# Tokens by slot: from scatters through memory to products kept in SBUF

### What is the reference?

```python
counts = jnp.bincount(e_flat, length=N_EXPERTS)
padded = (counts + ROUTE_BLOCK - 1) // ROUTE_BLOCK * ROUTE_BLOCK
...
dest = pad_start[e_sorted] + (jnp.arange(n_assign) - count_start[e_sorted])
x_buf = jnp.zeros((n_blocks * ROUTE_BLOCK, D), h.dtype).at[dest].set(xf[tok_sorted])
...
def one_block(args):
    xb, e = args
    hid = jax.nn.silu(xb @ w_gate[e]) * (xb @ w_up[e])
    return hid @ w_down[e]
...
y = y_buf[dest] * gate_sorted[:, None].astype(h.dtype)
```

### What was edited?

`route` no longer scatters. VectorE splits each slot into its block (slot >> 7) and its row in the block (slot & 127), marks the block with the token's number (`in_block`) and the row with a one (`in_row`). For each tile of 128 tokens and each choice TensorE multiplies the two and sums all 32 products in one PSUM tile of 128 rows by 64 blocks, which VectorE copies to the SBUF tile `slot_tokens`. In `experts`, GpSimd copies a column of that tile in place of the load from DRAM. The loop that writes zeros moves: it stands after the loads for experts 2 to 15 and ahead of those for experts 16 to 31. The constants `c_iota` and `c_tokens` become wider or float, and `c_slot0` goes.

```diff
-        iota, before, ones = sb("iota", [P, 64]), sb("before", [P, P]), sb("ones_f", [P, P])
-        tokens = sb("token_ids", [P, TILES], I32)
+        iota, before, ones = sb("iota", [P, P]), sb("before", [P, P]), sb("ones_f", [P, P])
+        tokens = sb("token_ids", [P, TILES])
+
+        ROWS = TOP_K * TILES
+        slot_int, slot_part = sb("slot_int", [P, 2, ROWS], I32), sb("slot_part", [P, 2, ROWS])
+        in_block, in_row = sb("block_marked", [P, TOP_K, TILES, N_BLOCKS]), sb("row_marked", [P, ROWS, P])
...
+        by_slot = ps("slot_tokens_sum", [P, N_BLOCKS])
...
-                sp.dma_start(dr["slot_token"], dr["c_slot0"]).then_inc(cleared, 16)
...
-                dve.tensor_copy(dest[:, :, :], col[:, 0:TOP_K, :]).then_inc(marks["dest"], 1)
+                link(dve.tensor_copy(dest[:, :, :], col[:, 0:TOP_K, :]))
+
+                flat = lambda x: x.rearrange("p k t -> p (k t)")
+                link(ts(slot_int[:, 0, :], flat(dest[:, :, :]), 7, None, ALU.logical_shift_right))
+                own.mark(ts(slot_int[:, 1, :], flat(dest[:, :, :]), P - 1, None, ALU.bitwise_and))
+                own.wait()
+                link(dve.tensor_copy(slot_part[:, :, :], slot_int[:, :, :]))
+                marked = in_block[:, :, :, :].rearrange("p k t b -> p (k t) b")
+                link(tt(marked, slot_part[:, 0, :].unsqueeze(2).broadcast_to([P, ROWS, N_BLOCKS]),
+                        iota[:, 0:N_BLOCKS].unsqueeze(1).broadcast_to([P, ROWS, N_BLOCKS]), ALU.is_equal))
+                for k in range(TOP_K):
+                    own.mark(tt(in_block[:, k, :, :], in_block[:, k, :, :], along(tokens[:, :], N_BLOCKS), ALU.mult))
+                own.wait()
+                for k in range(TOP_K):
+                    half = slice(k * TILES, (k + 1) * TILES)
+                    tt(in_row[:, half, :], slot_part[:, 1, half].unsqueeze(2).broadcast_to([P, TILES, P]),
+                       iota[:, :].unsqueeze(1).broadcast_to([P, TILES, P]), ALU.is_equal).then_inc(marks["rows"], 1)
 
                 link(tt(cmp[:, :, :], incl[0:1, :].unsqueeze(1).broadcast_to([1, N_BLOCKS, N]),
                         iota[0:1, 0:N_BLOCKS].unsqueeze(2).broadcast_to([1, N_BLOCKS, N]), ALU.is_le))
...
+                dve.wait_ge(placed, 1)
+                link(dve.tensor_copy(slot_tokens[:, :], by_slot[:, :]))
...
-            @block.gpsimd
-            def _(pool):
-                pool.wait_ge(cleared, 16)
-                pool.wait_ge(marks["dest"], 1)
-                n = 0
-                for t in range(TILES):
-                    for k in range(TOP_K):
-                        if n >= 2:
-                            pool.wait_ge(scattered[n % 2], 16 * (n // 2))
-                        pool.indirect_dma_start(dr["slot_token"], bass.IndirectOffsetOnAxis(ap=dest[:, k, t:t + 1], axis=0),
-                                                tokens[:, t:t + 1], None).then_inc(scattered[n % 2], 16)
-                        n += 1
-                for x in range(2):
-                    pool.wait_ge(scattered[x], 16 * (n // 2))
+                for k in range(TOP_K):
+                    pe.wait_ge(marks["rows"], k + 1)
+                    for t in range(TILES):
+                        n = k * TILES + t
+                        ins = pe.matmul(by_slot[:, :], in_row[:, n, :], in_block[:, k, t, :], start=n == 0, stop=n == ROWS - 1)
+                ins.then_inc(placed, 1)
...
                 last = last_block(sp)
+                def load_pair(i):
+                    for j in range(2):
+                        freed = sp.value_load(table[0:1, BT_FREED, bass.ds(i * 2 + (j - 2), 1)], min_val=2, max_val=2 * N_BLOCKS + 2)
+                        for which, done in enumerate((gate_ready, up_ready, down_ready)):
+                            sp.wait_ge(done.sem, freed)
+                            weights.load(sp, which, i * 2 + j, j)
+
+                with sp.Fori(1, N_EXPERTS // 4) as i:
+                    load_pair(i)
                 sp.wait_ge(zeros_set, 1)
                 with sp.Fori(0, N_BLOCKS) as b:
                     with sp.If(b >= last + 1):
                         sp.dma_start(tile_rows(dr["y"], b).rearrange("p (a w) -> p a w", w=ZW),
                                      zeros[:, :].unsqueeze(1).broadcast_to([P, D_MODEL // ZW, ZW])).then_inc(zeroed, 16)
-                with sp.Fori(1, N_EXPERTS // 2) as i:
-                    for j in range(2):
-                        freed = sp.value_load(table[0:1, BT_FREED, bass.ds(i * 2 + (j - 2), 1)], min_val=2, max_val=2 * N_BLOCKS + 2)
-                        for which, done in enumerate((gate_ready, up_ready, down_ready)):
-                            sp.wait_ge(done.sem, freed)
-                            weights.load(sp, which, i * 2 + j, j)
+                with sp.Fori(N_EXPERTS // 4, N_EXPERTS // 2) as i:
+                    load_pair(i)
                 for landed in (weights.gate_in, weights.up_in, weights.down_in):
                     for j in range(2):
                         sp.wait_ge(landed[j], W_DMAS * (N_EXPERTS // 2))
@@ -2103,18 +2121,18 @@
 
             @block.gpsimd
             def _(pool):
-                def gather(b, j, k):
+                def gather(b, j):
 
                     if not early(b, 2):
                         pool.wait_ge(*turned.now(b - 2))
-                    pool.dma_start(ids[:, j, :], tile_rows(dr["slot_token"], b)).then_inc(ids_in[j], 16)
-                    pool.wait_ge(ids_in[j], k)
+                    pool.tensor_copy(ids[:, j, :], slot_tokens[:, at_block(b)]).then_inc(ids_ready.sem, 1)
+                    pool.wait_ge(*ids_ready.now(b))
                     pool.sem_inc(passed, 1)
                     pool.indirect_dma_start(rows[:, j, :], None, dr["h2"], bass.IndirectOffsetOnAxis(ap=ids[:, j, :], axis=0)).then_inc(gathered[j], 16)
 
                 for b in range(2):
-                    gather(b, b, 16)
-                block_loop(pool, last_block(pool), lambda b, j: gather(b + 1, 1 - j, of_parity(b + 1, 1 - j)))
+                    gather(b, b)
+                block_loop(pool, last_block(pool), lambda b, j: gather(b + 1, 1 - j))
...
-    dr["slot_token"] = nc.dram_tensor("scratch_slot_token", (SLOTS + P, 1), I32, kind="Internal").ap()
...
+            slot_tokens = sb("slot_tokens", [P, N_BLOCKS], I32)
...
-    out["c_iota"] = np.broadcast_to(np.arange(64, dtype=f), (P, 64)).copy()
-    out["c_slot0"] = np.zeros((SLOTS + P, 1), np.int32)
-    out["c_tokens"] = (np.arange(TILES)[None, :] * P + p[:, None]).astype(np.int32)
+    out["c_iota"] = np.broadcast_to(np.arange(P, dtype=f), (P, P)).copy()
+    out["c_tokens"] = (np.arange(TILES)[None, :] * P + p[:, None]).astype(f)
```

More of the change, by code:

```diff
@@ L1789, with route @@
 W_DMAS = 16
-def route(nc, top, dr, logits, dest, gate, table, weights):
+def route(nc, top, dr, logits, dest, gate, table, slot_tokens, weights):
     G, E, N = N_GROUPS, PER_GROUP, N_EXPERTS
@@ L1820, in route @@
         rank, tot = ps("rank_in_tile", [P, TILES, N]), ps("tile_totals", [P, TILES, N])
-        consts_in, cleared, chain, act_done, counted = sem("f_consts"), sem("f_cleared"), sem("f_dve"), sem("f_act"), sem("f_counted")
-        marks = {n: sem(f"f_{n}") for n in ("group_diff", "fine_diff", "counts", "dest")}
-        scattered = [sem(f"f_scattered{k}") for k in range(2)]
+        by_slot = ps("slot_tokens_sum", [P, N_BLOCKS])
+        consts_in, chain, act_done, counted = sem("f_consts"), sem("f_dve"), sem("f_act"), sem("f_counted")
+        marks = {n: sem(f"f_{n}") for n in ("group_diff", "fine_diff", "counts", "rows")}
+        placed = sem("f_placed")
         with nc.Block() as block:
@@ L2000, in load_second, with experts @@
                 self.load(sp, which, e, e)
-def experts(nc, top, dr, table, weights):
+def experts(nc, top, dr, table, slot_tokens, weights):
     PIECE = KD * FF // 2
@@ L2039, in experts @@
         sp_settled, act_settled = sem("g_sp_settled"), sem("g_act_settled")
-        ids_in, gathered, stored = ev("ids", 16), ev("gathered", 16), ev("stored", 16)
+        ids_ready, gathered, stored = ct("ids_ready"), ev("gathered", 16), ev("stored", 16)
         last_stored = ev("last_stored", 16)
@@ L2474, in build @@
                     with Stage(nc) as stage:
-                        route(nc, stage, dr, logits, dest, gate, table, weights)
+                        route(nc, stage, dr, logits, dest, gate, table, slot_tokens, weights)
                 if until > 6:
                     with Stage(nc) as stage:
-                        experts(nc, stage, dr, table, weights)
+                        experts(nc, stage, dr, table, slot_tokens, weights)
             if until > 7:
```

### What does the profiler show before the change?

One profiled execution on the slowest core, in us unless ns is written; L12 is line 12 of the kernel. 1 busy time (PEld: TensorE's weight loads), 2 busy tenths in 40 slices (PEclk: granted clock), 3 DMA queues, 4 the chain that ended last, 5 costly groups with the idle time before them and its releaser, 6 DMA issues. The chain is left out here.

```text
span 3575.4 us, 59046 instructions
## 1 busy us (share of the span) xinstructions
PE 3131.1 (88%) x19008; PEld 2697.2 (75%) x19008; DVE 2453.5 (69%) x3741; ACT 1946.2 (54%) x3348; POOL 547.1 (15%) x597
## 2 busy tenths in 40 slices
PE   7996999499999996999999999799179999999960
PEld 5774877399999995888888888688168888888850
DVE  4555655545554445888888888555379999999956
ACT  4433553233333334777777777322068888878843
POOL 1110000255554530000000000000311011101112
PEclk9998999699999997999999999899589999999985
DMA  4224122211112114000000000454376799968828
GB/s 156 99 100 134 59 71 83 90 60 59 59 62 79 65 36 107 16 18 12 15 18 16 14 9 7 167 186 163 108 254 240 271 351 397 348 246 323 311 97 314
DMA packets 283653, 466.71 MB, mean 131 GB/s; under 512 B 65413, under 2 KB 138117, under 8 KB 282522
## 3 DMA queue, kind: packets, MB, share of 16 engines
q1 hardware_dynamic: 256042, 375.76, 30.6%
q0 software_dynamic: 20736, 65.07, 5.0%
q10 hardware_dynamic: 6768, 24.64, 1.7%
HBM read 358.45 MB, written 107.00 MB: 130 GB/s over the span
## 5 line engine op out<-in xcount | busy, mean ns | idle before, releaser
L1430 DVE TENSOR_REDUCE row_max<-scores 128x1 f32<-128x512 f32 x512 | 351.2, 686 | 54.9 <-PE scores L1340 52.9
L1507 ACT ACTIVATE probs_T<-probs_turned 128x512 fp32r<-128x512 f32 x512 | 295.3, 613 | 163.7 <-PE probs_turned L1354 163.7
L1340 PE MATMUL scores<-kT,qT_tile 128*128 128x512 f32 x1024 | 357.7, 431 | 29.2 <-ACT probs L1499 27.8
L1441 DVE TENSOR_TENSOR probs_T<-probs_turned,probs_T 128x512 fp32r<-128x512 f32 x512 | 341.8, 684 | 35.1 <-ACT probs_T L1507 28.0
L1365 PE MATMUL pv<-probs_T,v_parts 128*128 128x256 f32 x2080 | 352.5, 292 | 0.0
L1499 ACT ACTIVATE probs<-scores,minus_max 128x512 f32<-128x512 f32 x512 | 344.5, 693 | 5.8 <-DVE minus_max L1436 5.8
L1354 PE MATMUL probs_turned<-ident_d,probs 128*128 128x128 f32 x2048 | 316.7, 277 | 7.4 <-DVE probs_T L1441 1.4
L1365 PEld LDWEIGHTS pv<-probs_T,v_parts 128*128 128x128 f32 x2080 | 293.6, 189 | 29.3 <-ACT o_by_channel L1516 10.6
L1354 PEld LDWEIGHTS probs_turned<-ident_d,probs 128*128 128x128 f32 x2048 | 239.1, 140 | 74.5 <-DVE probs_T L1441 39.2
L2208 DVE TENSOR_TENSOR w_piece_rest<-w_up_slots,w_piece_first 128x2048 fp32r<-128x2048 f32 x94 | 215.5, 2293 | 54.5 <-ACT w_piece_first L2129 54.5
L2129 ACT ACTIVATE w_piece_first<-w_gate_slots 128x2048 fp32r x94 | 180.9, 1924 | 122.5 <-issue 70.3
(11 more groups left out here) (438 smaller groups left out, 7639.7 us busy)
## 6 DMA issues: line engine op xcount, KB each, us to landing
w_gate_slots<-in_w_gate SPq DMA_DIRECT2D x32, 2048.0 KB, 13.2
w_up_slots<-in_w_up SPq DMA_DIRECT2D x32, 2048.0 KB, 16.0
w_down_slots<-in_w_down SPq DMA_DIRECT2D x32, 2048.0 KB, 9.7
scratch_y<-y_block ACTq DMA_DIRECT2D x47, 512.0 KB, 6.4
scratch_y<-zeros_g SPq DMA_DIRECT2D x17, 512.0 KB, 6.9
x_in<-in_x SPq DMA_DIRECT2D x16, 512.0 KB, 4.0
scratch_xT<-xT_tile POOLq DMA_DIRECT2D x16, 512.0 KB, 4.5
scratch_feat<-features SPq DMA_DIRECT2D x8, 1024.0 KB, 4.2
```

The lines of the kernel that those rows point to most:

```text
L1340: ins = pe.matmul(sc[:, c, :], qT[:, j, h, :], kT[:, h // GROUP, part, c * 512:(c + 1) * 512], start=part == 0, stop=part == 1)
L1430: own.mark(dve.tensor_reduce(peak[:, h % 2, c:c + 1], sc[:, c, :], AX.X, ALU.max))
L1441: dve.tensor_tensor(part_of(h, 1, c), tr[:, c % TB, :, :], part_of(h, 0, c).bitcast(F32), ALU.subtract).then_inc(parts_ready.sem, 1)
L1507: act.activation(part_of(h, 0, c), tr[:, c % TB, :, :], ACT.Copy).then_inc(first_ready.sem, 1)
```

### How fast was the old version?

| what | value |
|---|---|
| time, median of 3 runs | 3582.39 us (3581.76 to 3583.64) |
| the profiled execution | 3577.03 us, its span 3575.4 us |
| PE, DVE, ACT, POOL busy over the span | 88%, 69%, 54%, 15% |
| stretch 2556 to 2596 us: PE, DVE, ACT, POOL busy | 0.00, 0.44, 0.00, 25.20 us |
| stretch 2604 to 2614 us: PE busy, granted clock | 7.40 us of 10, 0.50 |
| stretch 2660 to 2740 us: PE busy, granted clock, DMA share, GB/s | 80.00 us of 80, 1.00, 0.77, 277 |
| stretch 2980 to 3000 us: PE busy, granted clock, DMA share, GB/s | 20.00 us of 20, 1.00, 1.04, 396 |
| ACT's waits for gate weights, 2700 to 3450 us | 3.9 us, 8 times, longest 1.0 us |

### Faster or slower?

New time over old: 1.0024, so close to no change.

The changed kernel takes 3589.45 us (median of 18 runs, 3583.80 to 3594.44), the kernel before 3579.73 us (median of 18 runs, 3574.88 to 3585.34). The ratio is 1.0024, with a 95% interval of 1.0017 to 1.0031. By the two medians it is slower by 9.7 us, a quotient of 1.0027, which lies inside that interval. The profiled execution of the changed kernel took 3590.49 us, its span 3588.8 us.

The account below looks back on a forecast made before the run. The prediction took the expert stage to run at TensorE's pace. Its sum was 3582 - 28.5 (route and first gather) + 44 (gap and restart) = 3597.5 us; it predicted 3597 us, range 3580 to 3607 us.

Parts of the forecast that it names:

- The first step, the end of the routing stage: End of route: some 23 us of marking and products replace the scatters; the expert stage starts 26 us earlier.
- The first gather no longer waits for its token numbers: Start of the expert stage: the first gather's wait of 2.6 us for its token numbers goes.
- The gap of TensorE and the restart behind it, 44 us: Expert 16: its late gate load idles TensorE about 40 us; the restart at low clock costs about 4 us more.
- The hold of the sequencer: Moved zero loop: empty turns and stores hold up expert 16's gate load by 49 us or so.
- this is never won back: Rest of the expert stage after expert 16: nothing regains the loss, since the stage runs at TensorE's pace.
- The other outcome that was named: Moved loop quick enough for expert 16's load: only route's gain left, 3554 us; faster by over 0.2% had 0.13.

### Why was the prediction right in direction and wrong in size?

**The main cause.** The kernel became slower because the loop that writes zeros was moved into the stream of weight loads, and not because of the new way to the token numbers. With the loop put back alone the changed kernel took 3548.88 us, against 3580.60 us before the change; with only the loop moved the old kernel took 3619.19 us. So the token numbers in SBUF give about 30 us (31.7 us from 3580.60 to 3548.88 us; 29.7 us from 3619.19 to 3589.45 us, the time of the changed kernel), and the moved loop costs 38.6 us in the old kernel (3580.60 to 3619.19 us) and 40.6 us in the new one (3548.88 to 3589.45 us).

**How the loop costs it.** SyncE issues the weight loads in program order, and the loop stands ahead of expert 16's gate load. From the load ahead of the loop to this one it is 50.15 us: 24.3 us are about 47 turns whose condition is false, 23.8 us the 17 stores. The load had some 10 us to spare (50.15 us of hold made 39.55 us of wait on ScalarE, which splits the weights; with the loop begun at block 32, 32 empty turns fewer, it was 36.82 us and 27.0 us). It was already one of the tightest places: a run of experts with one block each, 17.7 us of computation for 6 MB of weights, DMA share 1.04 in the kernel before. A loop of 64 turns without any store in that place, with the stores back at the head of the stage, still held the load for 33.07 us and cost 19.2 us. At the head of the stage the whole loop costs 1.1 to 1.9 us, by which the fourth block's rows then come later behind the third's (18.8 to 19.6 us in place of 17.7 us). In the kernel with the loop put back expert 2's gate load is issued at 2630 us, and no wait of ScalarE for gate weights is over 0.4 us in the whole stage.

The Trainium skill, "DMA: Bandwidth & Descriptors", section "Issuing engines are not separate DMA queues", says that to start DMAs from several engines saves only the sequencer's time to start them, which is usually small beside the DMA. For a single load the trace agrees: the issue took 0.38 us, and ScalarE could start on the first part 8.75 us after it. What was large here is what the sequencer did between two loads: 33.07 us without one store. The Trainium skill, "Advanced Engine Details and Errata", section "Control Flow Timing", gives about 108 ns for a compare-and-branch and 51 ns for an unconditional one; by it a turn with two of the first and one of the second would be an estimated 0.27 us, and the trace shows 0.50 to 0.52 us, so the measured turn is what to plan with.

**The first step, the end of the routing stage: right.** The prediction put some 23 us of marking and products between the ready slots and the next stage, in place of the scatters, and a gain of 26 us. It was 23.0 us from the ready slots to the next stage, and 26.35 us of gain. TensorE's 32 small products took 13.9 us at the low clock, for an estimate of 15 us, and ended last: VectorE, done with its table, waited 2.1 us for them.

**The first gather no longer waits for its token numbers: right.** A gain of 2.6 us was forecast; TensorE turned (transposed) the first block's rows 5.73 us after the start of the stage in place of 8.23 us, 2.5 us sooner.

**The gap of TensorE and the restart behind it, 44 us: the mechanism right, the size wrong.** This is the step that failed. The prediction let the moved loop make expert 16's gate load late, leave TensorE idle for about 40 us and cost about 4 us more at the low clock behind it. The hold of the sequencer was forecast as 49 us and was 50.15 us; the distance from ScalarE's need to the load's landing came out at about 40 us and was 39.55 us. But the forecast took the wait of ScalarE for the idle time of TensorE. ScalarE works ahead. In the kernel before, TensorE began a block's gate products 8.77 us after ScalarE's first split of the block (3010.95 to 3019.72 us); behind the gap it was 5.61 us (3026.67 to 3032.28 us). While ScalarE stood still, from 2987.1 us, TensorE had products left to do until 2996.4 us, and it was idle for 35.84 us and not for 40 us. The restart was taken as 4 us, from the first 10 us of the expert stage at half clock. Behind the gap only about eight products ran slow (0.43 us from start to start in place of 0.23 us, the first 0.59 us), some 1.7 us, and with a short wait of 0.34 us for VectorE the restart cost 2.26 us: from expert 16's first gate product to the turning of the next block's rows it was 10.91 us in place of 8.65 us. That this is never won back, as the prediction said, was right: with only the loop moved in the old kernel the way from that product to the end of the stage took 451.54 us, for 449.14 us before, 2.4 us more. (In the changed kernel it took 449.12 us, but only since the last block is 2.3 us shorter there, as told below.) So the term is 35.98 + 2.26 = 38.2 us in the traces and 38.6 to 40.6 us by the times, for 44 us forecast.

The Trainium skill, "TensorE: Matmul & The Clock Gate", section "What's actually happening", says that the slow clock is the resting state and that activity lifts it. The trace agrees: with TensorE idle the granted clock was 0.54 from 3000 to 3020 us and 0.50 (1.2 GHz) from 3020 to 3030 us; TensorE began again at 3032.28 us, and from 3040 us on it was 1.00 (2.4 GHz).

**What the sum left out.** The last block, from the turning of its rows to the next stage, takes 48.4 to 49.7 us in the changed kernel and in the three kernels made from it by putting back, shortening or emptying the loop, but 51.1 us in the two with the old code. It is a gain of the new code of about 2.3 us that the prediction did not have. 1.5 us of it is an idle stretch of TensorE that no semaphore explains, 6.8 us in both old ones and 5.3 us in all four new ones; its row in the kernel before, then in the changed kernel:

```profile
3451.51 1.09 PE L2266 MATMUL hidden_turned<-ident_g,hidden 128*128 128x128 f32 x4 [6.80 <-issue]
3464.81 1.09 PE L2284 MATMUL hidden_turned<-ident_g,hidden 128*128 128x128 f32 x4 [5.26 <-issue]
```

The other is on the side of the loop: away from the head of the stage it no longer slows the fourth block, whose rows then come 17.7 us behind the third's in place of 18.8 us. From the first block's rows to the third's it is 30.8 to 33.8 us in the six traces, with 2.6 us between two kernels that have the same code there, so that nothing of this is put down to the change. From the fourth block on TensorE bounds the stage at 17.7 us a block, and the waits of ScalarE for gate weights (3.9 us in the kernel before, 1.6 us with the loop put back) cost nothing: to the last block it is 778.84 and 778.90 us. The traces thus give 26.35 + 2.5 + 2.3 = 31.2 us of gain, for the 31.7 us that the loop put back alone shows and 28.5 us forecast.

**The sum.** Forecast: 44 - 28.5 = 15.5 us slower. Measured with the parts taken singly: 38.6 - 31.7 = 6.9 us; with both together: 9.7 us. The 2.8 us between the two lie within the spread of the runs (about 7 us among the four of each). The loss was forecast 5.4 us too large (or 3.4 us, by the 40.6 us in the new kernel) and the gain 3.2 us too small. The other outcome that was named, only the gain of the routing being left, is what the kernel with the loop put back ahead of the loads shows: 3548.88 us, for 3554 us named.

**What stays open.** From `route` on the two traces differ by 6.7 us, the medians by 9.7 us. The rest stands ahead of `route`, where the code is the same: the six traces reach `route` at 2518.9 and 2521.5 us with the old code and at 2522.7 to 2528.0 us with the new. The old kernel's times alone spread over 10 us, so that six traces do not settle whether the new code has a part in it. Why TensorE's idle stretch in the last block is shorter with the new code no run shows.

### What carries over to other kernels?

A sequencer that issues prefetches is a resource with a length of its own: count what stands ahead of the tightest load in program order, turns of loops with a false condition too, and put such work where the next loads have the most room. When a wait is carried over to the engine that bounds the kernel, subtract the work that this engine still has in front of it. And when one change has two parts, time each alone: here one of them gained 30 us and hid behind the other's loss of 39 us.

### What did the runs show that was not expected?

GpSimd's copy of one column of token numbers (128x1) takes 0.18 us in the first four copies, whose column is fixed in the program, and 1.13 us in the 44 behind them, whose column comes from a register (medians); the issue of the gather behind it has a median of 2.35 us, where it was 1.0 us before:

```profile
L2128 POOL COPY row_tokens<-slot_tokens x48: 181/1130/1142, 2576.4 to 3416.1; 128x1 int32 x44, 128x1 int32<-128x1 int32 x4
L2131 POOL DMA_INDIRECT rows<-scratch_h,row_tokens x48: 964/2347/2713, 2577.5 to 3418.1; - x48
```

(The three numbers are the least, median and greatest duration in ns.) It costs nothing here, as GpSimd then waits over 13 us for TensorE in each block. Whether it is the address from a register or the work of VectorE beside it was not tried. A turn of a SyncE loop with a false condition, at 0.50 to 0.52 us, is the other number that was not expected to be so large: 47 of them are as long as 17 stores of 0.5 MB each.
